# A hybrid encoder layer on one core: the recurrent units taken as forward/backward pairs

## The edit

Units become pairs: one block `c` with both directions at once. Each direction has its own TR, TI, A0 and TT (`lru`, `lru_more`; the second TI is the first 768 elements of `gB`), and a scan writes its result over TR, so HF is gone. PE makes the 8 gate results of a pair in a row and then four fillers; the last pair is followed by the `mix` products and all eight `gr` products. ACT drains the 8 gates behind one wait on `rec_sum`, runs the two Exp and two Tanh, drains two fillers, takes both roots and drains the other two fillers. DVE's layer norm is split into statistics and the normalising passes; for the first two `v` tiles of a pair the statistics come in front of the roots' products and the passes behind the sum, the others come wholly behind the sum. `mix` is drained before the decay steps of the last pair. To make room in SBUF, `zeros` is halved to 256 columns and the scratch tensor is filled by twelve transfers with 1 KB rows instead of six with 2 KB; the squares of B throw their output into `wsT`; and since `gB` is in use, `g_ffn` is loaded behind the last recurrent work.

```diff
-        TR, TI, A0, TT, HF = (regR[:, j * NTOK:(j + 1) * NTOK] for j in range(5))
+        lru = [regR[:, j * NTOK:(j + 1) * NTOK] for j in range(5)]
...
-        zeros = sb("zeros", [P, 512])
+        zeros = sb("zeros", [P, 256])
+        lru_more = sb("lru_more", [P, 2 * NTOK])
+        TR, TI = (lru[0], lru[4]), (lru[1], gB[:, 0:NTOK])
+        A0, TT = (lru[2], lru_more[:, 0:NTOK]), (lru[3], lru_more[:, NTOK:2 * NTOK])
...
+        fillers = [["v0", "v1", "v2", "v3"], ["v4", "v5", "u0", "u1"], ["u2", "u3", "u4", "u5"],
+                   [f"mix{hh}" for hh in range(NH)] + gates_right]
+        for c in range(C4):
+            groups += [(f"gate{c}{d}{g}{s}", "act") for d in range(2) for g in range(2) for s in range(2)]
+            groups += [(x, "dve" if x[:3] == "mix" else "act") for x in fillers[c]]
...
# SP
-            for j in range(2):
-                cols = slice(j * 512, (j + 1) * 512)
+            for j in range(4):
+                cols = slice(j * 256, (j + 1) * 256)
...
# ACT
             act.wait_ge(norm_done, NT)
-            act.dma_start(gB[:], g_ffn[0].partition_broadcast(P)).then_inc(gB_in, 16)
...
+            for c in range(C4):
+                if c == 0:
+                    act.wait_ge(decay_ready, 1)
+                else:
+                    act.wait_ge(rec_sum, c)
+                for d in range(2):
+                    col = d * C4 + c
+                    for g, dst in enumerate((TR[d], TI[d])):
+                        for s, (t0, n) in enumerate(SEGS):
+                            drain(f"gate{c}{d}{g}{s}", dst[:, t0:t0 + n], ACT.Tanh, scale=0.5, bias=...)
+                for d in range(2):
+                    col = d * C4 + c
+                    act.wait_ge(act_drained, drain_count[f"gate{c}{d}01"])
+                    nc.scalar.activation(A0[d], TR[d], ACT.Exp, ...).then_inc(rec_exp, 1)
+                    nc.scalar.activation(TT[d], TR[d], ACT.Tanh, ...).then_inc(rec_exp, 1)
+                if c == 2:
+                    split_high(act, "gr")
+                if c < 3:
+                    for name in fillers[c][:2]:
+                        fill(name)
+                for d in range(2):
+                    act.wait_ge(rec_m2, 2 * c + d + 1)
+                    nc.scalar.activation(TR[d], TR[d], ACT.Sqrt, scale=0.25).then_inc(rec_mult, 1)
+                if c < 3:
+                    for name in fillers[c][2:]:
+                        fill(name)
+                else:
+                    act.wait_ge(zeroed, 16 * 12)
+                    act.wait_ge(dve_drained, drain_count["mix7"])
+                    for i in range(NT):
+                        nc.scalar.activation(wsT[:, 0:4, :]..., u_tm[:, i, :], ACT.Square, accum_out=usum[:, i:i + 1]).then_inc(us_sq, 1)
+                        act.wait_ge(us_sq, i + 1)
+                    split_high(act, "wo0")
+                    for name in gates_right:
+                        fill(name)
...
                 nc.scalar.activation(xc_hi[:, c, :], xc[:, c, :], ACT.Copy, ...).then_inc(rec_high, 1)
+            act.dma_start(gB[:], g_ffn[0].partition_broadcast(P)).then_inc(gB_in, 16)
             split_high(act, "wo1", 32)
...
# DVE
+            for c in range(C4):
+                for d in range(2):
+                    dve.wait_ge(act_drained, drain_count[f"gate{c}{d}11"])
+                    link(V.scalar_tensor_tensor(out=TI[d], in0=TI[d], scalar=1.0, in1=xc[:, c, :], ...))
+                if c == 3:
+                    for hh in range(NH):
+                        take_mix(hh)
+                for d in range(2):
+                    dve.wait_ge(rec_exp, 2 * (2 * c + d + 1))
+                    link(V.scalar_tensor_tensor(out=TT[d], in0=A0[d], scalar=1.0, in1=TT[d], ...))
+                    link(V.tensor_scalar(A0[d], TT[d], -1.0, 1.0, ALU.mult, ALU.add))
+                    V.scalar_tensor_tensor(out=TR[d], in0=A0[d], scalar=1.0, in1=TT[d], ...).then_inc(rec_m2, 1)
+                early_v, late_v = (((0, 1), (2, 3)), ((4, 5), ()), ((), ()), ((), ()))[c]
+                for i in early_v:
+                    v_statistics(i)
+                for d in range(2):
+                    dve.wait_ge(rec_mult, 2 * c + d + 1)
+                    link(V.tensor_tensor(TI[d], TI[d], TR[d], ALU.mult))
+                    for t0, n in SEGS:
+                        way = slice(t0, t0 + n) if d == 0 else slice(t0 + n - 1, t0 - 1 if t0 else None, -1)
+                        V.tensor_tensor_scan(TR[d][:, way], A0[d][:, way], TI[d][:, way], 0.0, ...).then_inc(scan_part, 1)
+                dve.wait_ge(scan_part, 4 * (c + 1))
+                V.tensor_tensor(xc[:, c, :], TR[0], TR[1], ALU.add).then_inc(rec_sum, 1)
+                for i in early_v:
+                    v_normalised(i)
+                for i in late_v:
+                    v_statistics(i)
+                for i in late_v:
+                    v_normalised(i)
+            dve.wait_ge(us_rstd, 1)
+            for i in range(NT):
+                V.tensor_scalar(u_tm[:, i, :], u_tm[:, i, :], urstd[:, i:i + 1], None, ALU.mult).then_inc(us_scaled, 1)
```

More of the change, by code:

```diff
@@ L740, in filler @@
                     channel_major("gr", int(name[2]), int(name[3]))
-            for unit in range(8):
-                c, d = unit // 2, unit % 2
+            for c in range(C4):
                 wait_drained(pe, f"xr{c}1")
-                if unit == 0:
+                if c == 0:
                     pe.wait_ge(wbd_in, 16 * 8)
[L747 to L752, removed]
+                for d in range(2):
+                    for g in range(2):
+                        w = wbd[:, ((d * 2 + g) * C4 + c) * P:((d * 2 + g) * C4 + c + 1) * P]
+                        for s, (t0, n) in enumerate(SEGS):
+                            name = f"gate{c}{d}{g}{s}"
+                            product(name, ps(name)[:, 0:n], [(w, xc[:, c, t0:t0 + n])])
+                for name in fillers[c]:
                     filler(name)
@@ L1028, in fill @@
                     drain(name, gr[:, int(name[2]), t0:t0 + n], ACT.Gelu_apprx_tanh)
[L1030 to L1033, removed]
+            for c in range(C4):
+                if c == 0:
                     act.wait_ge(decay_ready, 1)
                 else:
[L1037 to L1051, removed]
-                    split_high(act, "gr")
[L1053 to L1057, removed]
@@ new lines, in _ @@
+                    act.wait_ge(rec_sum, c)
+                for d in range(2):
+                    col = d * C4 + c
+                    for g, dst in enumerate((TR[d], TI[d])):
+                        for s, (t0, n) in enumerate(SEGS):
+                            drain(f"gate{c}{d}{g}{s}", dst[:, t0:t0 + n], ACT.Tanh, scale=0.5, bias=hb[:, g * 8 + col:g * 8 + col + 1])
+                for d in range(2):
+                    col = d * C4 + c
+                    act.wait_ge(act_drained, drain_count[f"gate{c}{d}01"])
+                    nc.scalar.activation(A0[d], TR[d], ACT.Exp, scale=c4[:, col:col + 1], bias=c4[:, col:col + 1]).then_inc(rec_exp, 1)
+                    nc.scalar.activation(TT[d], TR[d], ACT.Tanh, scale=c2[:, col:col + 1], bias=c2[:, col:col + 1]).then_inc(rec_exp, 1)
@@ L1283, in _ @@
                                            op0=ALU.mult, op1=ALU.add).then_inc(dve_drained, 1)
[L1285 to L1332, removed]
```

39 lines of the change are left out of this document (28 added, 11 removed).

## The computation

```python
n = rms_norm(h, g_mix); z = n @ w_in                   # 2048 columns: xr | gr | zu | zv, 512 each
xc = centred_depthwise_conv(xr)                         # 4 taps over tokens
for d in (forward, backward):                           # per direction
    r = sigmoid(xc @ w_a[d] + b_a[d]); i = sigmoid(xc @ w_x[d] + b_x[d])   # 8 heads of 64
    log_a = -8 * r * softplus(-lam[d]); a = exp(log_a); mult = sqrt(-expm1(2 * log_a))
    h_d = scan(a, mult * i * xc)                        # h[t] = a[t] * h[t-1] + b[t], or from the end
A = (h_forward + h_backward) * gelu(gr)
v = layer_norm(gelu(zv), ln_g, ln_b)                    # over 512 channels
B = gelu(zu) * (W_s v + b_s)                            # W_s 128x128 per head, chunks of 128 tokens
h = h + concat(rms_norm(A), rms_norm(B)) @ w_out
```

## Where the time went without the edit

| what | value |
|---|---|
| median of 3 runs | 829.83 us (823.94 to 829.98) |
| the profiled execution | 821.25 us |
| its span in the profile | 819.3 us |
| PE busy in the span | 749.1 us (91%) |
| DVE, ACT, POOL busy | 395.1, 323.3, 120.5 us |
| mean granted TensorE clock | 0.964 of full speed |

### One profiled run, no edit

The page is one execution under the profiler, slowest core; times in us unless marked ns, Lnnn a source line. Parts: engine busy times, 40 slices in busy tenths (PEclk is TensorE's granted clock), DMA queues, the critical chain, the costliest instruction groups (busy, mean ns, idle before and its releaser), DMA issues.

```text
span 819.3 us, 12049 instructions
## 1 busy us (share of the span) xinstructions
PE 749.1 (91%) x4560; PEld 639.0 (78%) x4561; DVE 395.1 (48%) x640; ACT 323.3 (39%) x548; POOL 120.5 (15%) x147
## 2 busy tenths in 40 slices
PE   3899977879999981999999999999999999899995
PEld 3787755668788871997999879899999999747884
DVE  5776766564735447532233313333333333266763
ACT  6406456766700220533333322334444333274331
POOL 5406005001400101000000000000000000052110
PEclk9899998989999995899999999999999999999998
DMA  9809912200405254698697775799998889254011
GB/s 309 287 1 327 270 36 106 103 0 1 155 1 201 82 196 177 230 345 290 256 344 278 287 250 203 266 345 316 331 344 321 324 317 364 81 184 140 36 78 51
DMA packets 72958, 168.56 MB, mean 206 GB/s; under 512 B 7452, under 2 KB 9304, under 8 KB 72920
## 3 DMA queue, kind: packets, MB, share of 16 engines
q1 hardware_dynamic: 64936, 141.03, 48.6%
q0 software_dynamic: 4448, 14.62, 5.8%
q10 hardware_dynamic: 3536, 12.39, 3.8%
HBM read 143.97 MB, written 24.05 MB: 205 GB/s over the span
## 4 chain that ended last, share of the span: by engine, by line
PE 73%; DVE 2%; ACT 2%; issue 1%; DMA 0%; POOL 0%; POOLq 0%; ACTq 0%; DVEq 0%
PE bank L853 30%; PE bank L689 20%; PE bank L862 5%; PE bank L864 5%; PE bank L863 5%; PE bank L678 4%; PE bank L842 2%; PE bank L670 2%; PE bank L844 1%; PE bank L777 1%; DMA regT<-n_scratch,idsi 0%; ACT ring_r L403 0%; DVE regN L1233 0%; ACT regN L991 0%; ACT regR L995 0%
## 5 line engine op out<-in xcount | busy, mean ns | idle before, releaser
L689 PE MATMUL bank<-ring_r,regT_r 128*128 128x512 f32 x624 | 163.8, 396 | 1.7 <-DVE regT_r L1336 1.7
L689 PEld LDWEIGHTS bank<-ring_r,regT_r 128*128 128x128 f32 x624 | 116.8, 188 | 29.3 <-issue 3.9
L853 PE MATMUL bank<-regT,ring 128*128 128x128 f32 (+1 forms) x1024 | 125.2, 284 | 0.7 <-ACT regT L1101 0.6
L853 PEld LDWEIGHTS bank<-regT,ring 128*128 128x128 f32 x1024 | 123.2, 193 | 2.7 <-issue 2.3
L853 PE MATMUL bank<-regN,ring 128*128 128x128 f32 (+1 forms) x1024 | 123.1, 281 | 0.0
L853 PEld LDWEIGHTS bank<-regN,ring 128*128 128x128 f32 x1024 | 122.2, 191 | 0.9
L689 PE MATMUL bank<-regT_r,ring_r 128*128 128x256 f32 (+1 forms) x256 | 65.1, 344 | 4.7 <-DVE ring_r L411 3.5
L597 POOL DMA_INDIRECT regT<-n_scratch,idsi x17 | 15.9, 938 | 333.7 <-PE bank L844 312.9
L991 ACT ACTIVATE regN<-h 128x1024 f32<-128x1024 f32 x24 | 25.4, 1059 | 100.1 <-DVE h L1351 62.0
L863 PE MATMUL bank<-ring_r,regR_r 128*128 128x512 f32 (+1 forms) x160 | 63.1, 394 | 0.0
L1538 DVE TENSOR_TENSOR regR<-regR,bank 128x320 f32<-128x320 f32 x32 | 15.5, 486 | 97.2 <-ACT regR L1108 97.2
(11 more groups left out here) (257 smaller groups left out, 1212.6 us busy)
## 6 DMA issues: line engine op xcount, KB each, us to landing
ring<-in_w_exp_down SPq DMA_DIRECT2D x16, 2048.0 KB, 15.1
ring<-in_w_exp_gate SPq DMA_DIRECT2D x16, 2048.0 KB, 8.4
ring<-in_w_exp_up SPq DMA_DIRECT2D x16, 2048.0 KB, 16.2
ring<-in_w_in SPq DMA_DIRECT2D x4, 2048.0 KB, 10.7
y_scratch<-zeros SPq DMA_DIRECT2D x2, 2816.0 KB, 19.6
y_scratch<-regN ACTq DMA_DIRECT2D x11, 384.0 KB
h<-in_x_sample SPq DMA_DIRECT2D x8, 512.0 KB, 8.2
y_scratch<-zeros SPq DMA_DIRECT2D x2, 2048.0 KB, 17.9
```

The costliest lines, as they stand in the source:

```text
L689: q = nc.tensor.matmul(out, a, b, start=(n == 0), stop=(n == len(passes) - 1))
L853: q = nc.tensor.matmul(bank[b][:, col:col + n], slot3(s)[:, k, f * P:(f + 1) * P], moe["xT", par][:, k, 0:n], start=(k == 0), stop=(k == K ...
```

## Forecast, written ahead of the run

PE was the bound, losing 13.8 us in units 3 to 5 and 10.0 in unit 6 to gaps and slow restarts; these 23.8 us off the median 829.83 gave 806.0, range 797 to 816.

## Timing with the edit

The edit saved 3.2% of the run time.

| | before | after |
|---|---|---|
| median of 4 executions | 829.56 us (823.94 to 829.98) | 798.97 us (797.31 to 800.71) |
| ratio | | 0.968 (95% interval 0.964 to 0.972) |
| the profiled execution | 821.25 us | 797.31 us |
| its span | 819.3 us | 795.4 us |
| stretch from unit or pair 0's first gate to the transposes of B | 148.4 us | 124.6 us |

The change is faster, inside the predicted range. The profiled spans differ by 23.9 us, as forecast (23.8); the medians differ by 30.6, which was not.

A forecast was written before the change was run, and what follows sets the result against it.

The forecast's parts named there:

- What bounds it: PE in units 3 to 6: it stands for gate drains held up by shared temporaries, then restarts at a slow clock.
- PE's sum: PE from the first gate to B's transposes: without gaps they start at 185.8 instead of 209.66, 23.8 us earlier.
- The pair's chain: Hand-overs between PE, ACT and DVE within a pair: scan sum at T + 25.7, pair 2 T + 28.2, before PE waits.
- the walk: Step-by-step timing of a pair from T, PE's start on its gates; the sum may come as late as T + 30.4.
- Layer norm "cost nothing": DVE's norm passes behind the sum: in pair 0 some 9 us into pair 1, without delaying the roots' products.
- POOL and DVE: POOL's gr-column pass beside DVE in pair 2: adds about 3 us, sum at T + 28.2, 2.2 us before PE stands.
- the lock for a whole pass: Worst case in pair 2: POOL locks DVE out for its whole pass, sum at T + 31.1, 0.7 us too late.
- The fill: Scratch tensor filled in 1 KB rows: ends between 103 and 145 us, 145 taken, hidden unless later than 175.6.
- `g_ffn`: Its later load, one transfer of 7.2 us, is hidden behind 34.4 us of PE work before the second norm.
- The sum: Whole kernel: 23.8 us off the profiled 821.25 gives 797.4; off the median 829.83 gives the forecast 806.0.
- rival 1: A joint or two between pairs still stall, costing 7.9 us at most, to 814; chance 12%.
- Rivals 1 to 3: Joints stall (12%, 814); something fixed in time takes back half the gain (4%, 818); pair chain longer everywhere (3%, 839.7).

The follow-up runs named there:

- the unit-order runs: Kernel before with own temporaries per direction, units in old order: 804.16 us, ratio 0.9785; the same with mix drained before unit 6's decay steps: 806.08 us.

## Looking back

### Why the prediction was right, and where it was off

*What bounds it.* Right: PE waited for gate drains held up by shared temporaries; with these gone, so are the gaps and the half clock behind them. The run with own temporaries alone shows it: the gaps of units 3 to 5 go with them and nothing else of the order.

*PE's sum.* Right to 0.1 us: transposes at 185.94 for 185.8.

*The pair's chain.* Right for the sums (25.9, 25.5, 29.3 for 25.7, 25.7, 28.2). The point from which PE waits was T + 30.4 by the walk and is 31.7 to 32.1 by the runs: I had charged a table load before the next pair's Tanh drains, and in the trace after Tanh follows Gelu without one; the load comes before Exp. ACT in order of time, the last filler of pair 0 and the drains of pair 1:

```profile
88.59 0.60 ACT L998 ACTIVATE regN<-bank 128x512 f32<-128x512 f32 x1 [4.84 <-PE bank L692]
89.08 0.47 ACT L998 ACTIVATE regR<-bank,small 128x256 f32<-128x256 f32 x1
...
94.46 1.28 ACT L1046 ACT_TABLE_LOAD   x1
```

So no load stands between Gelu and Tanh here; the section on the kernel before, where the two need different tables, is wrong in this.

*"Two sets of temporaries would not do that by themselves; it is PE's cover that has grown from one unit's work to two units'."* Wrong. By the unit-order runs the temporaries alone give 17.0 of 23.8 us, with `mix` early 21.4, and what is left, the pairs, 2.4. With own temporaries ACT may drain a unit's gates while the unit in front is still with DVE, so the chain of one unit may last two units anyway; pairing is a second way to the same cover.

*Layer norm "cost nothing".* Right as the change has it; but the margin is used up if two tiles are moved whole (0.27 and 1.45 us gaps), so that in the pair order taking it apart is a part of the gain.

*POOL and DVE.* The row's estimate (28.2) was nearer to the 29.3 measured than the lock for a whole pass (31.1). *The fill*: I took 145 us from between 103 and 145; it was 104. *`g_ffn`*: no row waits for it.

*The sum.* The gain was right for the profiled executions, 23.9 us for 23.8; the step that failed is "I take the 23.8 off the median". That median, 829.83, was of three executions and stood 6 us over the 823.58 of 17, and the result's 4 executions of after (798.97) were drawn from a kernel whose later medians are 800.2 to 805.7. Hence 30.6 at first and 23.4, 20.9 and 19.0 us in the three later comparisons. Taken off 823.58, the 23.8 gives 799.8, and 800.22 was measured beside it; that a later median of the changed kernel, 805.66, comes near the forecast 806.0 is luck, a start 6 us too high against executions near their own upper end. The three comparisons ran on three chips, so whether the chip or the draw moves the changed kernel's median is open. (The range's upper end is called 816 by rival 1, which itself comes to 814; nothing hangs on it.)

That the kernel before spreads by its sums of squares as well is argued, not shown: its two profiles are of 821.25 and 820.99 us, and there is none of an execution near 830. Both show the same fall of the clock behind the same 48 matmuls, as short as in the changed kernel's profile of 797.31 us. The stretch of the first:

```profile
230.00:234.00 4.00, 4.00 (x14) 3.26 (x14) 0.17 (x1) 0.00 (x0) 1.54 (x2) 0.57 0.00 0
```

Rivals 1 to 3 did not occur; rival 1 (a joint stalls, 7.9 us) is what two tiles in front (gaps of 0.27 and 1.45 us) and four tiles (7.95 and a slow restart, 10.8 together) bring about.

### What to carry to other kernels

When an engine waits for a bank, follow the bank back to the drain that is late and from there to the buffer that the drain waits for: here a second set of temporaries gave most of the gain, before any reordering. Where a stage is handed round several engines, work out the latest time at which each hand-over still costs nothing, and put the work that is not due (here the layer norm) behind it. Compare a stage by its own stretch in the trace, which here repeats to 0.04 us, and take medians from many executions where the whole spreads by 1%.

### What the runs showed that I had not expected

The stretch repeats to 0.04 us while the whole program spreads by 9 us. Much of that spread hangs on one place: 48 one-column matmuls in a row, on a PE that is busy without a break, at whose end the granted clock is half for some 3 us in one execution and for over 9 in another. In three pieces between 512-column products they leave the clock at 1.00, and the spread is 2.5 us.

In the kernel before, a restart that was 1.5 us slower cost nothing, because the next gap, which ACT's drain ends, became as much shorter.

Rows of 2 KB, 1 KB and 512 B fill the scratch tensor in almost the same time (ends at 103, 104 and 108 us).
